# Scores of the first past tile by VectorE, from query rows sent through memory

**Profiler page.** The page is one execution under the profiler, slowest core; times in us unless marked ns, Lnnn a source line. Parts: engine busy times, 40 slices in busy tenths (PEclk is TensorE's granted clock), DMA queues, the critical chain, the costliest instruction groups (busy, mean ns, idle before and its releaser), DMA issues.

```text
span 492.1 us, 8922 instructions; the slowest of 8 cores (489.9 to 492.1 us)
## 1 busy us (share of the span) xinstructions
PE 479.3 (97%) x3787; PEld 425.3 (86%) x3787; DVE 250.4 (51%) x458; ACT 155.9 (32%) x266; POOL 21.3 (4%) x28
## 2 busy tenths in 40 slices
PE   4999999999999999999999999999999999999997
PEld 4778898888887898878988989785999999999997
DVE  3788865518433687823564833368233155743300
ACT  3634250023123496124453541443013114412100
POOL 0000000000000000004000330120000000000000
PEclk9999999999999999999999999899999999999999
DMA  8937114003100560507926699997987888858881
GB/s 197 329 126 203 43 54 140 1 1 106 66 1 1 149 197 3 202 0 233 279 102 215 206 307 335 316 311 282 314 256 266 300 284 285 296 196 267 282 306 47
DMA packets 19951, 92.35 MB, mean 188 GB/s; under 512 B 4088, under 2 KB 6144, under 8 KB 11464
## 3 DMA queue, kind: packets, MB, share of 16 engines
q1 hardware_dynamic: 17272, 74.74, 46.5%
q0 software_dynamic: 2352, 16.91, 10.8%
q10 hardware_dynamic: 288, 0.14, 0.2%
HBM read 90.00 MB, written 1.64 MB: 186 GB/s over the span
## 4 chain that ended last, share of the span: by engine, by line
PE 92%; DMA 2%; DVE 2%; ACT 1%; SPq 1%; issue 1%; ACTq 0%
PE psum L223 40%; PE psum L437 7%; PE psum L439 7%; PE psum L438 7%; PE psum L1154 3%; PE psum L541 3%; PE psum L542 3%; PE psum L543 3%; DMA scratch<-x_before_t 2%; PE psum L1170 2%; PE psum L270 2%; PE psum L1119 2%; PE psum L1336 1%; PE psum L1095 1%; PE psum L1280 1%; PE psum L1108 1%
## 5 line engine op out<-in xcount | busy, mean ns | idle before, releaser
L223 PE MATMUL psum<-h,weights 128*128 128x132 f32 x768 | 87.4, 276 | 0.0
L223 PEld LDWEIGHTS psum<-h,weights 128*128 128x128 f32 x768 | 86.9, 190 | 0.0
L223 PE MATMUL psum<-h_own,weights 128*128 128x132 f32 x576 | 69.1, 278 | 0.7 <-issue 0.3
L437 PE MATMUL psum<-w_high,h_high 128*128 128x512 f32 x168 | 67.9, 404 | 0.9 <-DVE fv_t L867 0.9
L223 PEld LDWEIGHTS psum<-h_own,weights 128*128 128x128 f32 x576 | 66.4, 190 | 2.6 <-issue 1.2
L439 PE MATMUL psum<-w_high,h_low 128*128 128x512 f32 x168 | 66.1, 394 | 0.0
L438 PE MATMUL psum<-w_low,h_high 128*128 128x512 f32 x112 | 44.4, 396 | 0.0
L437 PEld LDWEIGHTS psum<-w_high,h_high 128*128 128x128 f32 x168 | 31.5, 188 | 7.7 <-DVE fv_t L867 1.0
L439 PEld LDWEIGHTS psum<-w_high,h_low 128*128 128x128 f32 x168 | 31.7, 189 | 7.3
L1953 DVE TENSOR_TENSOR normed<-psum,rs 128x132 f32<-128x132 f32 x48 | 14.2, 295 | 43.1 <-PE psum L223 41.3
L223 PE MATMUL psum<-m,weights 128*128 128x132 f32 x256 | 29.0, 276 | 0.0
(11 more groups left out here) (343 smaller groups left out, 703.7 us busy)
## 6 DMA issues: line engine op xcount, KB each, us to landing
weights<-group SPq DMA_DIRECT2D x50, 1024.0 KB, 6.5
weights<-group SPq DMA_DIRECT2D x5, 768.0 KB, 8.2
x_again<-x_before SPq DMA_DIRECT2D x7, 512.0 KB, 11.0
scratch<-x_before_t SPq DMA_DIRECT2D x6, 512.0 KB, 8.5
weights_apart<-group SPq DMA_DIRECT2D x3, 768.0 KB, 8.0
weights<-group SPq DMA_DIRECT2D x3, 512.0 KB, 10.5
x_own<-x_own_t SPq DMA_DIRECT2D x1, 528.0 KB, 24.9
weights<-group SPq DMA_DIRECT2D x2, 256.0 KB, 4.3
```

The lines of the kernel that those rows point to most:

```text
L223: mm = pe.matmul(out[:, 0:NO], w[:, k, P * i:P * i + P], rhs[:, k, :], start=(k == 0), stop=(k == rows - 1))
L437: pe.matmul(banks.one(use), h_high[:, k, tokens], w_high[:, k, :], start=(k == 0), stop=False)
```

**Timings so far.**

| | before |
|---|---|
| time, median of 3 | 493.25 us |
| the profiled execution's own time | 494.02 us |
| its span, slowest core | 492.1 us |
| TensorE busy (matmuls) | 479.3 us, 97% |
| VectorE busy | 250.4 us, 51% |
| ScalarE busy | 155.9 us, 32% |
| DMA, mean rate | 188 GB/s |
| chain that ended last | PE 92%, DMA 2%, DVE 2%, ACT 1% |

**Task.**

```python
def fox_sample(q, k_new, v_new, logf_new, k_past, v_past, logf_past):
    ...
    s = jnp.einsum('bqhd,bkhd->bhqk', q, k_all, preferred_element_type=F32) * FOX_SCALE
    s = s + cq[..., :, None] - c[:, :, None, :]
    ...
    p = jax.nn.softmax(s, axis=-1).astype(v_all.dtype)
    return jnp.einsum('bhqk,bkhd->bqhd', p, v_all)

def retention_chunk(S_prev, qkv):
    ...
    scores = jnp.einsum('blhd,bmhd->bhlm', qf, kf) * decay[None]
    intra = jnp.einsum('bhlm,bmhe->blhe', scores, vf)
    ...
    S_new = jnp.exp(lg * L)[None, :, None, None] * S_prev + jnp.einsum('blhd,blhe->bhde', kdec, vf)
    return S_new, intra + cross
```

**Modification.** Key tile 0 is no longer turned. The queries (8 heads x 64 x 4 rows) are stored to DRAM and read back broadcast to all 128 partitions (1 MB on the SBUF side, in three pieces: into the buffer of the later probabilities, a new tile, and the gates that are written late). VectorE then forms tile 0's scores in 16 units (4 tokens of a partition x 4 query rows): three multiplies, of 256, 192 and 64 elements, with the query operand read at every fourth element, and one sum over 64 elements for 8 heads. The units are spread over its instruction stream: 3 in the prompt's attention, 1 + 1 + 1 ahead of the retention products, then 2, 1, 2, 2 and 3 between the tile copies. TensorE adds the result to PSUM with one identity product. The bias of each tile becomes one product in place of four. The new tokens' value transposes become one (from eight), their state products four (from eight), their output product one (from eight), over 32 rows, block-diagonal. Value tile 0 to 6 go into buffers 1 to 7, and value tile 7 into buffer 0 once all 16 units are done. ScalarE loads the Silu table with a warm-up instruction.

```diff
@@ sync, before attention
+            sp.wait_ge(fq_ready, 4)
+            for odd in range(2):
+                rows, cols = slice(HD * odd, HD * odd + HD), slice(DL * odd, DL * odd + DL)
+                sp.dma_start(e.q_in_rows[0].rearrange("(c o d q) -> o d c q", c=HP, o=2, d=HD)[odd],
+                             e.q_new[rows, :, cols]).then_inc(e.q_saved, 16)
+            sp.wait_ge(e.q_saved, 32)
@@ sync, attention
+            for first, last, place in q_rows:
+                sp.dma_start(place, e.q_in_rows[0, HD * DL * first:HD * DL * last].partition_broadcast(P)).then_inc(
+                    q_rows_landed, 16)
@@ TensorE
-                for f in range(TPC):
-                    mm = pe.matmul(out[SR * f:SR * f + SR, :], s_bias[:, TPC * j + f, :], e.ident[:], start=False,
-                                   stop=True, skip_group_check=True)
+                mm = pe.matmul(out, s_bias[:, TPC * j:TPC * j + TPC, :].rearrange("p t r -> p (t r)"), e.ident[:], start=False,
+                               stop=True, skip_group_check=True)
+            def add_direct_scores():
+                out = banks.one("past_s", P)
+                pe.wait_ge(direct_ready, TPC * DL)
+                pe.matmul(out, late_gates[:, HD * DL:HD * DL + P], e.ident[:], start=False, stop=False,
+                          skip_group_check=True)
...
-            turn_values("v_nat_new", DL, slice(P, NO), 4)
+            pe.transpose(banks.one("v_nat_new")[0:SR, 0:P], rv_new[:].rearrange("p h t -> p (h t)"), e.ident[:]).then_inc(banks.full("v_nat_new"), 1)
...
-            for h in range(H):
-                mm = pe.matmul(out[:, DL * h:DL * h + DL], v_nat_new[:, h, :], sc_new[:, h, :], start=False, stop=True,
-                               skip_group_check=True)
+            pe.matmul(out[:, 0:SR], v_nat_new[:], sc_new[:], start=False, stop=True, skip_group_check=True).then_inc(
+                banks.full("out_new"), 1)
...
-            for j in range(6, KCH):
-                turn_past(j)
-                score_past(j - 1)
+            score_past(5)
+            turn_past(7)
+            add_direct_scores()
+            score_past(6)
@@ VectorE
+            def score_directly(count):
+                for _ in range(count):
+                    f, q = divmod(units[0], DL)
...
+                    for first, last, place in q_rows:
+                        cols = slice(HD * first, HD * last)
+                        dve_steps.did(dve.tensor_tensor(
+                            q_times_k[:, cols], past[0][:, f, cols],
+                            place.rearrange("p (r q) -> p r q", q=DL)[:, :, q], ALU.mult))
+                    dve_steps.wait(dve)
+                    dve.tensor_reduce(direct_s[:, f, :].rearrange("p (h q) -> p h q", q=DL)[:, :, q],
+                                      q_times_k[:].rearrange("p (h d) -> p h d", h=H), AX, ALU.add).then_inc(direct_ready, 1)
...
-            take_past(2)
             take_past(3)
+            score_directly(2)
+            take_past(4)
+            score_directly(1)
...
-            take_past(4)
+            score_directly(2)
             take_past(5)
+            score_directly(2)
+            take_past(6)
+            score_directly(3)
             dve.wait_ge(o_root, 1)
             norm_outputs(0)
-            take_past(6)
             take_past(7)
```

More of the change, by code:

```diff
@@ L294, in build @@
         e.m_ready = S("retention_rows_ready")
+        e.q_in_rows, e.q_saved = nc.dram_tensor("q_in_rows", (1, H * HD * DL), F32).ap(), S("query_rows_saved")
         e.index, e.index_ready = index, S("index_ready")
@@ L1060, in attend @@
         q_decay_t, k_decay_t = sb("q_decay_t", [P, HP, NO]), sb("k_decay_t", [P, HP, NO])
-        decay_new, sc_new = sb("decay_new", [DL, H, DL]), sb("sc_new", [DL, H, DL])
+        decay_new, sc_new = sb("decay_new", [SR, SR]), sb("sc_new", [SR, SR])
+        k_rot_new, k_dec_new = sb("k_rot_new", [P, HP, 40]), sb("k_dec_new", [P, HP, 40])
+        rv_new = sb("rv_new", [P, H, DL])
         gamma, gamma_new = sb("gamma", [P, HP]), sb("gamma_new", [P, HP])
@@ L1065, in attend @@
         k_dec = sb("k_dec_t", [P, HP, NO])
-        k_nat_new, v_nat_new = sb("k_nat_new", [DL, HP, P]), sb("v_nat_new", [DL, H, DV])
+        k_nat_new, v_nat_new = sb("k_nat_new", [SR, HP, P]), sb("v_nat_new", [SR, DV])
         state_in, state_out, state_end = (sb(n, [P, HP, DV]) for n in ("state_before", "state_after", "state_end"))
+        query_rows = sb("query_rows", [P, 3 * HD * DL])
+        late_gates = rg_t[:, 5:H, :].rearrange("p h t -> p (h t)")
+        q_rows = ((0, 4, p_new[:, 0:SEQ]), (4, 7, query_rows[:]), (7, 8, late_gates[:, 0:HD * DL]))
+        q_times_k = o_new
+        direct_s = late_gates[:, HD * DL:HD * DL + P].rearrange("p (f r) -> p f r", f=TPC)
         o_sq = q_pad[:].rearrange("p c o t -> p (c o) t")
         const_landed, decay_landed = S("retention_constants_landed"), S("decay_landed")
+        q_rows_landed, direct_ready = S("query_rows_landed"), S("direct_scores_ready")
         f_gathered = S("log_f_gathered")
@@ L1075, in attend @@
         q_ready, k_ready = S("ret_q_ready"), S("ret_k_ready")
-        k_partner, q_partner = S("k_partner_ready"), S("q_partner_ready")
+        k_partner, q_partner, k_new_ready = S("k_partner_ready"), S("q_partner_ready"), S("new_keys_ready")
+        v_new_ready = S("new_values_ready")
         centred, o_squared, o_root, o_taken = S("o_centred"), S("o_squared"), S("o_root_ready"), S("o_taken")
@@ L1170, in score_past @@
                         pe.matmul(out[SR * f:SR * f + SR, :], q[:, SR * c:SR * c + SR], past_t[j % 2][:, c, P * f:P * f + P],
-                                  start=(j % 4 == 0 and c == 0), stop=False, skip_group_check=True)
-                for f in range(TPC):
-                    mm = pe.matmul(out[SR * f:SR * f + SR, :], s_bias[:, TPC * j + f, :], e.ident[:], start=False,
-                                   stop=True, skip_group_check=True)
+                                  start=(j in (1, KCH // 2) and c == 0), stop=False, skip_group_check=True)
+                mm = pe.matmul(out, s_bias[:, TPC * j:TPC * j + TPC, :].rearrange("p t r -> p (t r)"), e.ident[:], start=False,
+                               stop=True, skip_group_check=True)
                 mm.then_inc(past_scored if j + 1 < KCH else banks.full("past_s"), 1)
+            def add_direct_scores():
[3 more added lines that the diff above has]
+                          skip_group_check=True)
+                pe.matmul(out, s_bias[:, 0:TPC, :].rearrange("p t r -> p (t r)"), e.ident[:], start=False, stop=True,
+                          skip_group_check=True).then_inc(past_scored, 1)
             own(G_RG, "rg", 2)
@@ L1186, in tensor @@
             pe.matmul(out[:, 0:H], after[:], past_total[:], start=True, stop=True).then_inc(banks.full("later"), 1)
[L1188 to L1201, removed]
-            turn_values("v_nat_new", DL, slice(P, NO), 4)
+            for half in range(2):
+                use = ("v_nat", half)
+                out = e.single(pe, use)
+                for i in range(4):
+                    mm = pe.transpose(out[:, P * i:P * i + P], rv_t[:, 4 * half + i, 0:P], e.ident[:])
+                mm.then_inc(banks.full(use), 1)
+            banks.open(pe, "v_nat_new", 4)
+            pe.wait_ge(v_new_ready, 1)
+            pe.transpose(banks.one("v_nat_new")[0:SR, 0:P], rv_new[:].rearrange("p h t -> p (h t)"), e.ident[:]).then_inc(banks.full("v_nat_new"), 1)
+            turn_past(1)
             out = e.single(pe, "new_sums")
@@ L1205, in tensor @@
             pe.matmul(out[0:DL, 0:H], neg_upto[:], f_new[:], start=True, stop=True).then_inc(banks.full("new_sums"), 1)
-            turn_past(0)
             own(G_RG, "rg", 3)
             pe.wait_ge(k_ready, 2)
-            for use, rows, cols in (("k_nat", P, slice(0, P)), ("k_nat_new", DL, slice(P, NO))):
+            pe.wait_ge(k_new_ready, 4)
+            rot_new, dec_new = (t[:].rearrange("p c r -> p (c r)") for t in (k_rot_new, k_dec_new))
+            for use, rows in (("k_nat", P), ("k_nat_new", SR)):
                 out = e.single(pe, use)
                 for c in range(HP):
-                    mm = pe.transpose(out[0:rows, P * c:P * c + P], k_dec[:, c, cols], e.ident[:])
+                    mm = pe.transpose(out[0:rows, P * c:P * c + P], k_dec[:, c, 0:P] if rows == P else
+                                      dec_new[:, SR * c:SR * c + SR], e.ident[:])
                 mm.then_inc(banks.full(use), 1)
-            turn_past(1)
-            score_past(0)
+            turn_past(2)
+            score_past(1)
             pe.wait_ge(q_ready, 2)
@@ L1236, in tensor @@
             own_scores(1)
-            for use in ("k_nat", "k_nat_new", ("v_nat", 0), ("v_nat", 1), ("v_nat_new", 0), ("v_nat_new", 1)):
+            for use in ("k_nat", "k_nat_new", ("v_nat", 0), ("v_nat", 1), "v_nat_new"):
                 banks.wait_read(pe, use)
```

(126 more changed lines are left out.)

11 lines of the change are left out of this document (5 added, 6 removed).

**Effect.** The changed kernel takes 510.1 us (median, 508.7 to 510.9) against 493.3 us before: a ratio of 1.034 by these medians, interval 1.026 to 1.035. It is slower by 17 us. Time is lost in two places, and not by the same amount on each core.

The account below looks back on a forecast made before the run. VectorE was to take over from TensorE as the bound from about 310 us: TensorE's 6 to 7 us gain is eaten by some 6 us of waiting, and last scores come about 1 us later. Forecast 494.2 us, range 490.2 to 497.2.

Parts of the forecast that it names:

- VectorE taking over as the bound: From about 310 us VectorE, in order, was to replace TensorE as what bounds the stage; slower had chance 0.46.
- A unit takes 2.0 us, since the query operand is read at every fourth element: VectorE's 16 units: 1.6 us each plus 0.4 for the strided query operand; if free (the other side), 491.3 us.
- The eight units after 307 us meet 13.7 us of idle time, so 1 us is lost: VectorE, 307 to 333 us: 16 us of units against 13.7 idle, less a 1.2 copy; last scores about 1 us later.
- TensorE waits some 6 us: From about 310 us TensorE waits some 6 us for VectorE's tile copies and 16 units, so its gain is eaten.
- The clock that had fallen behind the eight small output products: TensorE's granted clock of 0.79 right behind the small products may recover, for about 1 us.
- The added DMA traffic has room and should not show: The DMA traffic added by the change has room earlier and should not show; no size was given.
- TensorE is relieved of 6 to 7 us: Taken alone, tile 0's turning 1.9, scores 0.9, output products 1.7, bias, transposes and state 1.5, clock 1 us: 6 to 7.

**Why the prediction was wrong.**

The prediction was 494.2 us, range 490.2 to 497.2, with VectorE taking over as the bound. Measured were 510.1 us against 493.3: the direction was right, and so was VectorE as what TensorE waits for. The size was not: the sum took more idle time to be filled than could be, put the added DMA traffic at nothing, and had no term for TensorE's clock falling behind its waits. **The main cause is VectorE's time for the 16 units: TensorE waits for the last of them (4.8 us) and for tile copies that stand behind them (0.8 and 1.1 us), and its clock falls behind the longest wait.** With each unit cut to a copy of 8 elements and everything else left, the kernel took 493.1 us (ratio to before 1.0006, 0.9975 to 1.0038): all 17 us gone.

Point by point:

- *A unit takes 2.0 us, since the query operand is read at every fourth element.* Right: 2.0 us. The price of 0.62 us for 256 elements had been read from a sum at a step of eight floats; that a multiply with one operand at a step of four costs the same (0.623 us) was luck. With adjacent elements in its place a unit took 1.58 us and the kernel 502.7 us, against 494.6 us before. From the multiplies of 256 and 64 elements, an element costs (623 - 267) / 192 = 1.85 ns at a step of four and (422 - 218) / 192 = 1.06 ns side by side. The Trainium skill, page "SBUF — State Buffer", section "Door 1: The DMA port swizzle", states that SBUF has lines of 16 bytes and that an access which crosses to a new line pays a penalty. Every fourth float is in a new line each time, and the trace agrees: 1.85 against 1.06 ns.

- *The eight units after 307 us meet 13.7 us of idle time, so 1 us is lost.* This is the term that was mis-sized first. The 13.7 us were summed from 307 to 333 us, but the units stand ahead of the copy of tile 7, which came at 327.06 us. These are rows of VectorE before, on core 7, from which the sum was made (start, duration, in brackets the idle time ahead):

```profile
307.34 1.23 DVE L1630 COPY turned<-psum 128x1024 f32<-128x1024 f32 x1 [6.37 <-PE psum L1154]
...
327.06 1.22 DVE L1630 COPY turned<-psum 128x1024 f32<-128x1024 f32 x1 [1.56 <-PE psum L1154]
...
332.05 0.69 DVE L1717 TENSOR_REDUCE s_tops<-psum 128x1 f32<-128x512 f32 x1 [2.53 <-PE psum L1173]
```

Between the two copies VectorE idled for 10.4 us; 2.8 us lay behind the second, where it waits for the last scores. In the changed kernel one tile less is turned, so the copy at the start of this stretch is that of tile 4 (309.07 us on the same core). The eight units follow it, the copy of tile 7 comes at 333.12 us, and only 0.8 us of idle time is left between the two. So 16 us of units met 9.6 us; less the copy that fell away (1.2), about 5 us are lost and not 1. Measured, the stretch grew from 19.7 to 24.1 us, and it began 1.7 us later. On this core, which the late loads of the query rows (below) hardly touched, the last bias product, behind which the softmax begins, came 6.1 us later than before (337.8 against 331.7 us), and the core ended 5.9 us later (498.0 against 492.1).

- *TensorE waits some 6 us.* Nearly right: from 310 us on, its waits on the slowest core (core 1) came to 7.7 us (4.76 for the last unit, the rest 0.8 to 1.1 each). But the clock falling behind a wait was not in the sum. Behind the longest wait the granted clock on that core was 0.52 for 10 us, so mostly the lower of its two levels, and 16 records of a projection took 3.89 us in place of 1.97. An estimate from the rows of that core, of what the clock cost there: 0.9 us on the scores of tile 6, 1.9 on the projection, 0.5 on the scores of tile 7 and 0.6 on two small groups, about 4 us. On five of the eight cores, behind the same wait, the 16 records took 2.07 us; what decides this was not found. The clock that had fallen behind the eight small output products before did recover, but that was worth 1.4 us (the next six records took 3.74 us where it fell and 2.33 where it did not) and concerned two cores.

- *The added DMA traffic has room and should not show.* Wrong: a term put at nothing, without a number. The loads of query rows are issued behind 13 loads of constants and land at 250.5 us on the slowest core; VectorE stood still for 4.0 us ahead of its first unit, TensorE for 3.5 us, and the prompt's attention ended 7 us later than before (287.6 against 280.4 us). In the kernel before, the DMA engines of core 7 were busy for a share of 0.91 to 0.96 from 230 to 250 us already, when these loads now travel. With the same loads issued ahead of the constants the kernel took 503.6 us: 6.5 us less. With each unit cut to a copy of 8 elements, moving the loads changed nothing that can be measured (494.1 against 493.1 us): there TensorE waited 0.9 us behind the late rows on core 1, in place of 3.5.

- *TensorE is relieved of 6 to 7 us.* Too high, and of no use to the whole. With each unit cut to a copy, the stretch from the end of the prompt's attention to the last bias product was 2.3 us shorter than before on one core and 5.0 us on another. One bias product of 128 columns takes 0.32 us from its start to the next group's, the four before took 0.33, and the new tokens' state products take 1.09 us against 1.02: nothing gained there. With only the small products changed, and tile 0 left with TensorE, the kernel took 493.2 us (ratio 1.0004). And where the units were cut and most cores became faster, one of them ran into the last tile of past values (2.0 us of waiting, then half clock) and the slowest core ended where it had ended before.

The parts overlap and do not add up: cutting the units gives back 17 us, loading the query rows ahead of the constants 6.5, reading adjacent elements 7 to 9. What remains open is why the slowest core gains nothing once the units are cut. The wait for the last past values was seen on it, but which traffic holds them was not tried.

**What to carry to other kernels.**

Idle time of an in-order engine can be filled only where it lies: count what lies ahead of the next instruction that another engine waits for, not the sum over the stage. A new input of an early instruction needs its own place in the order of DMA issues; one late load stops everything behind its first reader. And when TensorE waits some microseconds, price the clock behind the wait, not the wait alone: here the same wait of 4.8 us was followed by 16 records in 2.07 us on some cores and in 3.89 on others.

**What the runs showed of the hardware that was not expected.**

- A step of four floats in one of two SBUF operands made VectorE's multiply 1.85 ns an element in place of 1.06.
- SyncE's issue of a load of 0.1 KB took 3.27 us on core 1 and 3.87 us on core 7 (one of 64 KB 3.57 and 1.48) when a dozen loads had been issued before it and the DMA engines were busy, where most of the first constants took 0.3 to 0.7 us.
- TensorE's clock fell to its lower level behind waits of 3.5 and 4.8 us on core 1, and also behind 2.0 us for the past values on core 5 of the kernel with the units cut; on core 1 it stayed at 1.00 from 290 to 330 us in spite of waits of 0.7 to 1.3 us. A wait's length alone did not tell: behind 3.01 us the clock stayed at 1.00 on core 3 and fell to 0.50 on core 6.
